# Retention in rounds: the order of a head's work on eight cores of a hybrid attention and retention layer

### Which function is being tuned?

```python
def step(s, inp):
    qb, kb, vb = inp                      # one chunk of 128 tokens
    inner = jnp.einsum('bhik,bhjk->bhij', qb, kb) * decay_in
    o = jnp.einsum('bhij,bhjv->bhiv', inner, vb) + jnp.einsum('bhik,bhkv->bhiv', qb, s) * q_dec
    s = s * chunk_dec + jnp.einsum('bhjk,bhjv->bhkv', kb * k_dec, vb)
    return s, o
...
orr = of + ob[:, ::-1]
orr = _layernorm(orr, LN_EPS).reshape(b, n, E_R) * p['ret_gn_g'].astype(F32)
orr = (orr.astype(x.dtype) * jax.nn.silu(zr)) @ p['w_pr']
```

### Which lines change?

The unit of order becomes a round. Round h holds all of head h's T, z, qt, kt, U, its aa0 and aa1, and of the head before it aa2, oo and ot; nine rounds cover eight heads. Each engine has its own table of a round (ROUND_PE, ROUND_ACT, ROUND_DVE, ROUND_POOL); an entry is a kind, a number and how many heads back it works. T 6 to 9 come first, then T 0 to 5.

Other parts of it:

- oo leaves the ring and goes to the state banks 7, 5 and 6; the other 25 units of a round share the ring of five.
- U has its products sorted: 19 of 128 stationary columns, then 11 of 64. It now waits also until nm of the head before is done.
- kt takes 128 stationary columns (q and k), and its copy uses the upper 64 partitions; krT and qpl have 128 partitions, krT's lower ones are zero (one more clearing by GpSimd), so that aa has 128 rows.
- The copies to stB are three entries of ScalarE: sp (two pieces, from stP), sf and sb. oo0 waits only for sp, oo1 and oo2 for all.
- c1 begins with stP and fin; c2 holds the last four steps alone. SyncE stores fin as soon as it is there.
- GpSimd loads WR of head h + 1 at the start of round h, once z2 of head h - 1 is done.

```diff
--- before.py
+++ after.py
@@ -202,8 +202,8 @@
     t.vr = [p3.alloc(f"vr{i}", [128, 20, 128], BF16) for i in range(2)]
     t.tzr = [p3.alloc(f"tzr{i}", [128, NQ_TOK], BF16) for i in range(2)]
     t.qdT = p3.alloc("qdT", [128, NQ_TOK], BF16)
-    t.qpl = p3.alloc("qpl", [64, NQ_TOK], BF16)
-    t.krT = p3.alloc("krT", [64, NQ_TOK], BF16)
+    t.qpl = p3.alloc("qpl", [128, NQ_TOK], BF16)
+    t.krT = p3.alloc("krT", [128, NQ_TOK], BF16)
     t.stS = p3.alloc("stS", [128, 8, 128])
     t.stP = p3.alloc("stP", [128, 2, 128])
     t.stB = p3.alloc("stB", [128, 12, 128], BF16)
@@ -1093,70 +1093,40 @@
 
 
 
-BIG_UNITS = tuple(("T", a) for a in range(10)) + (("z", 0), ("z", 1), ("z", 2))
-SMALL = ((("qt", 0), ("kt", 0)), (("U", 0),), (("qt", 1), ("kt", 1)), (("qt", 2), ("kt", 2)), (("aa", 0),), (("aa", 1),),
-         (("aa", 2),), (("oo", 0),), (("oo", 1),), (("oo", 2),), (("ot", 0),), (("ot", 1),), (("ot", 2),))
+
+ROUND_PE = (("T", 6, 0), ("aa", 2, 1), ("T", 7, 0), ("oo", 0, 1), ("T", 8, 0), ("T", 9, 0), ("T", 0, 0), ("oo", 1, 1),
+            ("T", 1, 0), ("ot", 0, 1), ("T", 2, 0), ("T", 3, 0), ("oo", 2, 1), ("qt", 0, 0), ("kt", 0, 0), ("T", 4, 0),
+            ("ot", 1, 1), ("T", 5, 0), ("aa", 0, 0), ("qt", 1, 0), ("kt", 1, 0), ("z", 0, 0), ("ot", 2, 1), ("z", 1, 0),
+            ("qt", 2, 0), ("kt", 2, 0), ("aa", 1, 0), ("U", 0, 0), ("z", 2, 0))
+ROUND_DVE = (("T", 6, 0), ("c2", 0, 1), ("aa", 2, 1), ("T", 7, 0), ("oo", 0, 1), ("T", 8, 0), ("T", 9, 0), ("T", 0, 0),
+             ("oo", 1, 1), ("T", 1, 0), ("ot", 0, 1), ("T", 2, 0), ("T", 3, 0), ("qt", 0, 0), ("oo", 2, 1), ("T", 4, 0),
+             ("ot", 1, 1), ("T", 5, 0), ("aa", 0, 0), ("qt", 1, 0), ("ot", 2, 1), ("qt", 2, 0), ("aa", 1, 0), ("c1", 0, 0))
+ROUND_ACT = (("T", 6, 0), ("sp", 0, 1), ("T", 7, 0), ("T", 8, 0), ("sf", 0, 1), ("T", 9, 0), ("sb", 0, 1), ("T", 0, 0),
+             ("nm", 0, 1), ("T", 1, 0), ("T", 2, 0), ("nm", 1, 1), ("T", 3, 0), ("qt", 0, 0), ("kt", 0, 0), ("T", 4, 0),
+             ("T", 5, 0), ("nm", 2, 1), ("qt", 1, 0), ("kt", 1, 0), ("z", 0, 0), ("z", 1, 0), ("qt", 2, 0), ("kt", 2, 0),
+             ("z", 2, 0))
+ROUND_POOL = (("load", 0, 0), ("oo", 0, 1), ("oo", 1, 1), ("dup", 0, 0), ("dup", 1, 0), ("oo", 2, 1), ("dup", 2, 0))
 NB3 = 5
+OO_BANK = (7, 5, 6)
+KD_AT = {6: 1, 7: 2, 8: 3, 9: 4, 0: 5, 1: 6, 2: 7, 3: 8, 4: 9, 5: 10}
+
+
+def rounds(table):
+    return [(kind, h - back, a) for h in range(9) for kind, a, back in table if 0 <= h - back < 8]
 
 
 def plan_retention():
 
     p = NS()
...
+    units = [ev for ev in rounds(ROUND_PE) if ev[0] != "U"]
+    turning = [ev for ev in units if ev[0] != "oo"]
+    p.unit = {ev: i for i, ev in enumerate(units)}
+    p.bank = {ev: i % NB3 for i, ev in enumerate(turning)}
+    p.bank.update({ev: OO_BANK[ev[2]] for ev in units if ev[0] == "oo"})
+    p.before = {ev: turning[i - NB3] for i, ev in enumerate(turning) if i >= NB3}
+    act, dve = rounds(ROUND_ACT), rounds(ROUND_DVE)
+    p.act_at = {ev: sum(e[0] in ("T", "z", "qt", "kt", "nm") for e in act[:i + 1]) for i, ev in enumerate(act)}
+    p.dve_at = {ev: sum(e[0] in ("aa", "ot") for e in dve[:i + 1]) for i, ev in enumerate(dve)}
     return p
 
 
@@ -1172,20 +1142,20 @@
         if kind in ("aa", "ot"):
             pe.wait_ge(s.b_dve, PLAN3.dve_at[kind, h, a])
         else:
-            pe.wait_ge(s.b_act, PLAN3.act_at["nm" if kind == "oo" else kind, h, a])
+            pe.wait_ge(s.b_act, PLAN3.act_at[kind, h, a])
 
 
 def pe_ret(nc, d, t, s):
     pe = nc.tensor
     PS = t.PS
-    for ev in PLAN3.pe:
+    for ev in rounds(ROUND_PE):
         kind, h, a = ev
         i = h % 2
         if kind != "U":
             wait_bank3(pe, s, ev)
             b = B3[ev]
         if kind == "T":
-            if a == 0:
+            if a == 6:
                 pe.wait_ge((s.wr_ld0, s.wr_ld1)[i], 16 * (h // 2 + 1))
             c0 = 0 if a < 6 else 64
             for t2 in range(2):
@@ -1207,31 +1177,35 @@
             ins.then_inc(s.r_pe, 1)
         elif kind == "kt":
             for c4 in range(4):
-                ins = pe.matmul(PS[0:64, b, c4 * 128:(c4 + 1) * 128], lhsT=t.qk[i][:, a * 4 + c4, 128:192], rhs=t.identb,
+                ins = pe.matmul(PS[:, b, c4 * 128:(c4 + 1) * 128], lhsT=t.qk[i][:, a * 4 + c4, 64:192], rhs=t.identb,
                                 start=True, stop=True)
             ins.then_inc(s.r_pe, 1)
         elif kind == "U":
             pe.wait_ge(s.kd, 10 * (h + 1))
-            pe.wait_ge(s.b_act, PLAN3.act_at["T", h, 9])
+            pe.wait_ge(s.b_act, PLAN3.act_at["T", h, 5])
             if h:
                 pe.wait_ge(s.stc, 10 * h)
+                pe.wait_ge(s.b_act, PLAN3.act_at["nm", h - 1, 2])
             for n in range(8):
                 pe.matmul(PS[:, 5, 0:128], lhsT=t.kd[i][:, 12 + n, :], rhs=t.vr[i][:, 12 + n, :],
                           start=(n == 0), stop=(n == 7))
             for n in range(4):
-                pb, sl = n % 2, n // 2
-                out = PS[:, 7, n * 128:(n + 1) * 128]
-                ty, tx = 2 * pb + 1 - sl, 2 * pb + sl
-                pe.matmul(out, lhsT=t.kd[i][:, ty, :], rhs=t.vr[i][:, ty, :], start=True, stop=True)
-                pe.matmul(PS[0:64, 7, n * 128:(n + 1) * 128], lhsT=t.kd[i][:, tx, 0:64], rhs=t.vr[i][:, tx, :],
+                tile = 2 * (n % 2) + 1 - n // 2
+                pe.matmul(PS[:, 7, n * 128:(n + 1) * 128], lhsT=t.kd[i][:, tile, :], rhs=t.vr[i][:, tile, :], start=True, stop=True)
+            for n in range(7):
+                b, c0 = 5 + (n + 1) // 4, (n + 1) % 4 * 128
+                pe.matmul(PS[:, b, c0:c0 + 128], lhsT=t.kd[i][:, 11 - n, :], rhs=t.vr[i][:, 11 - n, :], start=True, stop=True)
+            for n in range(4):
+                tile = 2 * (n % 2) + n // 2
+                pe.matmul(PS[0:64, 7, n * 128:(n + 1) * 128], lhsT=t.kd[i][:, tile, 0:64], rhs=t.vr[i][:, tile, :],
                           start=True, stop=True)
             for n in range(7):
                 b, c0 = 5 + (n + 1) // 4, (n + 1) % 4 * 128
-                pe.matmul(PS[:, b, c0:c0 + 128], lhsT=t.kd[i][:, 11 - n, :], rhs=t.vr[i][:, 11 - n, :], start=True, stop=True)
                 ins = pe.matmul(PS[0:64, b, c0:c0 + 128], lhsT=t.kd[i][:, 4 + n, 0:64], rhs=t.vr[i][:, 4 + n, :],
                                 start=True, stop=True)
             ins.then_inc(s.uu, 1)
         elif kind == "aa":
+            pe.wait_ge(s.stb0, 3)
             pe.wait_ge(s.b_act, PLAN3.act_at["kt", h, a])
             for c4 in range(4):
                 cols = slice((a * 4 + c4) * 128, (a * 4 + c4 + 1) * 128)
@@ -1241,7 +1215,8 @@
         elif kind == "oo":
             pe.wait_ge(s.b_dve, PLAN3.dve_at["aa", h, a])
             pe.wait_ge(s.qd, 3 * h + a + 1)
-            pe.wait_ge(s.stb, 4 * (h + 1))
+            pe.wait_ge(s.stc, 10 * h + 2 if a == 0 else 10 * (h + 1))
+            pe.wait_ge(s.stb, 4 * h + 2 if a == 0 else 4 * (h + 1))
             for c4 in range(4):
                 c = a * 4 + c4
                 out = PS[:, b, c4 * 128:(c4 + 1) * 128]
@@ -1260,14 +1235,14 @@
 def act_ret(nc, d, t, s):
     act = nc.scalar
     PS = t.PS
-    for ev in PLAN3.act:
+    for ev in rounds(ROUND_ACT):
         kind, h, a = ev
         i = h % 2
         if kind in ("T", "z", "qt", "kt"):
             b = B3[ev]
             act.wait_ge(s.r_pe, U3[ev] + 1)
         if kind == "T":
-            act.wait_ge(s.kd, 10 * h + a + 1)
+            act.wait_ge(s.kd, 10 * h + KD_AT[a])
             pv = PS[:, b, :].rearrange("p (t c) -> p t c", t=2)
             if a < 6:
                 act.activation(out=t.qk[i][:, a * 2:a * 2 + 2, :].rearrange("p t (b c) -> p t b c", b=3)[:, :, 0:3:2, :],
@@ -1280,16 +1255,19 @@
             act.activation(out=t.tzr[i][:, a * 512:(a + 1) * 512], in_=PS[:, b, :], func=AF.Silu).then_inc(s.b_act, 1)
         elif kind == "qt":
             act.wait_ge(s.qd, 3 * h + a + 1)
-            act.activation(out=t.qpl[:, a * 512:(a + 1) * 512], in_=PS[0:64, b, :], func=AF.Copy).then_inc(s.b_act, 1)
+            act.activation(out=t.qpl[:, a * 512:(a + 1) * 512], in_=PS[:, b, :], func=AF.Copy).then_inc(s.b_act, 1)
         elif kind == "kt":
-            act.activation(out=t.krT[:, a * 512:(a + 1) * 512], in_=PS[0:64, b, :], func=AF.Copy).then_inc(s.b_act, 1)
-        elif kind == "stb":
-            act.wait_ge(s.stc, 10 * (h + 1))
+            act.activation(out=t.krT[64:128, a * 512:(a + 1) * 512], in_=PS[64:128, b, :], func=AF.Copy).then_inc(s.b_act, 1)
+        elif kind == "sp":
+            act.wait_ge(s.stc, 10 * h + 1)
             if h:
                 act.wait_ge(s.r_pe, U3["oo", h - 1, 2] + 1)
             act.activation(out=t.stB[0:64, 1:4:2, :], in_=t.stP[0:64, :, :], func=AF.Copy).then_inc(s.stb, 1)
             act.activation(out=t.stB[64:128, 0:4:2, :], in_=t.stP[64:128, :, :], func=AF.Copy).then_inc(s.stb, 1)
+        elif kind == "sf":
+            act.wait_ge(s.stc, 10 * (h + 1))
```

(34 more changed lines are left out.)

### Where does the old version spend its time?

One profiled execution on the slowest core, in us unless ns is written; L12 is line 12 of the kernel. 1 busy time (PEld: TensorE's weight loads), 2 busy tenths in 40 slices (PEclk: granted clock), 3 DMA queues, 4 the chain that ended last, 5 costly groups with the idle time before them and its releaser, 6 DMA issues.

```text
span 1242.6 us, 26327 instructions; the slowest of 8 cores (1231.0 to 1242.6 us)
## 1 busy us (share of the span) xinstructions
PE 1021.4 (82%) x9205; PEld 642.9 (52%) x9296; DVE 550.1 (44%) x1480; ACT 571.8 (46%) x838; POOL 387.3 (31%) x552
## 2 busy tenths in 40 slices
PE   1355788899999989999987799889988279999993
PEld 1333545556565646465654676666666134444441
DVE  2244464654536363645442234444455311213674
ACT  1344446575565656565657345445555311121221
POOL 3123341331505051423310102222211258423556
PEclk8577899999999999999989899999999679999997
DMA  9995220201102020200020022212200268656954
GB/s 186 174 204 149 84 36 18 36 18 18 28 11 35 19 35 19 36 19 2 18 39 15 2 31 32 31 27 31 31 6 6 52 160 178 95 79 99 160 156 146
DMA packets 58032, 78.24 MB, mean 63 GB/s; under 512 B 5552, under 2 KB 48304, under 8 KB 57648
## 3 DMA queue, kind: packets, MB, share of 16 engines
q0 software_dynamic: 42640, 38.80, 22.5%
q1 hardware_dynamic: 13392, 37.30, 9.2%
q10 hardware_dynamic: 1872, 0.44, 0.2%
HBM read 103.80 MB, written 11.53 MB: 93 GB/s over the span
## 4 chain that ended last, share of the span: by engine, by line
PE 63%; DVE 9%; issue 9%; DMA 8%; ACT 6%; POOL 4%; DVEq 0%; ACTq 0%; POOLq 0%; SPq 0%
PE PS L1484 13%; PE PS L808 10%; PE PS L749 9%; PE PS L1194 8%; PE PS L787 6%; PE PS L746 5%; DMA s_wm<-w_mod 4%; PE PS L1199 3%; DMA s_WG<-wg 3%; ACT s_E L858 2%; DMA s_XT<-xs 2%; PE PS L1469 2%; DVE s_oa L995 1%; POOL s_Z L1583 1%; PE PS L818 1%
## 5 line engine op out<-in xcount | busy, mean ns | idle before, releaser
L858 ACT ACTIVATE s_E<-PS 128x1024 bf16<-128x1024 f32 x304 | 308.0, 1023 | 187.8 <-PE PS L787 187.5
L808 PE MATMUL PS<-s_vS,s_E 128*128 128x129 bf16 x2176 | 170.1, 221 | 15.4 <-ACT s_E L858 10.5
L808 PEld LDWEIGHTS PS<-s_vS,s_E 128*128 128x128 bf16 x2176 | 141.6, 98 | 66.2 <-issue 32.6
L749 PE MATMUL PS<-s_hTa,s_WA 128*128 128x512 bf16 x528 | 148.2, 388 | 5.1 <-issue 2.8
L1072 POOL TENSOR_TENSOR s_ss<-s_ss,s_eps 128x2 f32<-128x2 f32 x48 | 9.6, 201 | 324.1 <-DVE s_o L999 324.1
L787 PE MATMUL PS<-s_qT,s_kT 64*128 64x256 bf16 x1088 | 107.7, 277 | 0.0
L1484 PE MATMUL PS<-s_hTa,s_WG 128*128 128x512 bf16 x377 | 90.2, 392 | 20.2 <-DMA s_WG<-wg 19.9
L1194 PE MATMUL PS<-s_WR,s_hTa 128*128 128x256 bf16 x768 | 93.8, 278 | 7.9 <-ACT s_qpl L1283 6.7
L1194 PEld LDWEIGHTS PS<-s_WR,s_hTa 128*128 128x128 bf16 x768 | 73.3, 99 | 21.0 <-issue 9.0
L749 PEld LDWEIGHTS PS<-s_hTa,s_WA 128*128 128x128 bf16 x576 | 45.9, 99 | 60.9 <-issue 33.8
L1045 POOL TENSOR_TENSOR s_rs<-s_rs,s_ropeS 128x512 f32<-128x512 f32 x48 | 60.8, 1268 | 52.2 <-DVE s_rs L966 52.2
(11 more groups left out here) (181 smaller groups left out, 1814.4 us busy)
## 6 DMA issues: line engine op xcount, KB each, us to landing
s_WG<-wg POOLq DMA_DIRECT2D x16, 1024.0 KB, 10.5
s_XT<-xs SPq DMA_DIRECT2D x20, 512.0 KB, 8.2
s_WA<-wa POOLq DMA_DIRECT2D x8, 1024.0 KB, 10.1
...
s_WR<-wr POOLq DMA_DIRECT2D x8, 768.0 KB, 8.3
...
```

The lines of the kernel that those rows point to most:

```text
L749: ins = pe.matmul(PS[:, b, :], lhsT=W[:, x, c0:c0 + 128], rhs=hcols(t, x, a * 512, 512), start=(x == 0), stop=(x == 7))
L808: ins = pe.matmul(PS[:, 4 + qt, m * 256:m * 256 + 129], lhsT=E[:, m, j, qt * 128:(qt + 1) * 128], rhs=vap, start=(kp == 0 and j == 0 and m ...
L858: act.activation(out=t.E[gs % 3], in_=PS[:, b:b + 2, :].rearrange("p m (j q) -> p m j q", j=2), func=AF.Exp, scale=0.125).then_inc(s.ex, 1)
```

### What were the times without the change?

| what | value |
|---|---|
| median of 3 runs | 1244.4 us |
| lowest and highest | 1244.11, 1258.07 us |
| profiled execution, its own time | 1243.67 us |
| its span, slowest core | 1242.6 us |
| spans of the eight cores | 1231.0 to 1242.6 us |
| start and attention | up to 697 us |
| retention | 697 to 985 us |
| output stage | from 985 us |

### What was expected?

TensorE's own stream and short waits for its banks' readers bound the stage. 26.0 + 7x28.8 + 14.3 = 241.9 instead of 285.45 us saves 43.5: 1243.7 - 43.5 = 1200 us; forecast 1195 to 1211, wider range 1189 to 1221.

### Did it help?

Change in run time: -3.6%.

The changed kernel takes **1198.97 us** (median of 4 runs, 1198.45 to 1202.9), the kernel before, on the same chip, 1244.26 us. The ratio is 0.9642, 95% interval 0.9619 to 0.9664: 3.6% faster. Now and then an execution of either kernel takes some per cent longer, as the cores of one die are granted a lower clock; all ratios leave such executions out. The profiled execution has a span of 1197.5 us, on core 7.

What follows compares the result with a forecast made beforehand.

Steps and rivals of the forecast that it cites:

- (a): In each head's U, kt and aa: new shapes save 2.26 us in U and 1.0 elsewhere, leaving 26.7 of TensorE work.
- (b): One middle round in the new order, followed engine by engine: 26.7 us of work plus 2.1 of waits, 28.8 against 33.99.
- All three waits: TensorE's waits in a middle round: 0.54 us before oo0, 1.08 before oo1, 0.45 before ot2.
- the second wait: In a middle round, TensorE waits 1.08 us before oo1, which needs sb from ScalarE.
- (c): Round 0, without aa2, oo and ot but with 1.5 us for the clock low at the start: 26.0 us.
- (d): From the end of the last z to the load of WG: 14.3 us instead of 23.9, saving 9.6.
- the load behind it: Load of WG after the last root, 19.09 us on the chain: moves with the tail and keeps its length.
- Rival 3: New order's waits as long as the old: only shapes pay, 22 us, and the tail nothing; 1221 us, chance 0.04.
- Rival 4: TensorE's clock falls to 1.2 GHz at waits before oo0 and oo1; 1284 us with 12 us of work slowed; chance 0.02.

Runs made afterwards that it cites:

- Experiment 1: Changed kernel with U's products alternating between 128 and 64 stationary columns again; 1217.35 us, ratio 0.9806 to the kernel before.
- 5: Changed kernel with sf ahead of T8's read and sb ahead of T9's read on ScalarE; 1197.49 us, ratio 0.9648 to the kernel before.
- 6: Changed kernel with sb behind T0's reads on ScalarE; 1210.93 us, ratio 0.977 to the kernel before.
- Experiment 7: Changed kernel with the loads of WG 0 and 1 issued at the start of round 7, not after the last root; 1184.08 us, ratio 0.9541.
- experiment 3: Kernel before with the new shapes alone (U sorted, kt of 128 columns, aa of 128 rows), old order and banks; 1222.17 us, ratio 0.9837.
- experiment 9: Changed kernel with all old shapes (U alternating, kt of 64 columns, aa on 64 rows), new order and banks kept; 1227.85 us, ratio 0.9879.
- experiment 4: Changed kernel with oo in the ring of five banks and nm2 ahead of T5 on ScalarE; 1255.98 us, ratio 1.012 to the kernel before.

### Why was the prediction right, and where not?

**The time** (1200 us, measured 1199) and the sum: 26.0 + 7x28.8 + 14.3 = 241.9 us from the first projection to the load of WG; measured 26.75 (696.42 to 723.17) + 7x28.89 + 14.05 (925.37 to 939.42) = 243.0. The spans differ by 45.1 and the stretch by 42.4; the other 2.7 are outside it: this slowest core entered the stage 1.4 us earlier than that of before, and its output stage was 1.2 shorter. I had put that at nothing. So the stage saved 1.1 us less than forecast and the rest of the kernel 2.7 more: that the total came within 1 us is in part luck.

**(a) Shapes: right.** U in 1.89 us, forecast 1.87; qt with kt 0.45, aa 0.23, forecast 0.44 and 0.22. The work of a round is 28.89 - 1.95 = 26.9, forecast 26.7. Experiment 1 shows U's part as 2.2 us a round on the path. The clearing of krT's partitions 0 to 63 took 1.37 us (697.27 to 698.64), long before the first dup, and cost nothing. Experiment 1 also shows what I left out: the changes of shape cost in the clock as well.

**(b) The walk: right in its places, off in sizes.** All three waits are where I put them, by the releasers that I named: 0.52, 0.82, 0.61 us for 0.54, 1.08, 0.45. A sum of 1.95 for 2.1; the single errors, up to 0.26, partly cancel, and the work was 0.2 more than forecast, so the round's 28.8 for 28.89 is closer than its terms. Experiments 5 and 6 show that the second wait is set by the chain through sb, and that the next chain, T0's reads and nm0 before ot0, lay right under it. Here the walk missed: it had nm0 in time by 0.2 us, and it is 0.11 late. That is why 5 brought nothing.

**(c) The first round: the mis-sized term.** 1.5 us for the low clock; it was 2.2: T6 to T9, 64 products of 192 columns, took 7.41 us (696.42 to 703.83) instead of 5.24. The excess differs from core to core of this one execution, from 1.4 to 2.2, and this core has the largest; so it isn't a fixed price.

**(d) The tail: right.** 14.05 us for 14.3, and oo2 waited behind ot0 as walked. Experiment 7 shows that the load behind it stood whole on the path.

**The rivals.** Rival 3, that the order brings nothing, is refuted: the shapes alone give 21 us (experiment 3), order and banks alone 15 (experiment 9), both together 45. Most of the 9 us between 36 and 45 are the clock: four rounds of experiment 9 on its slowest core were 1.6 us longer by it and one of experiment 3 1.9, 8 us in all, an estimate.

**Rival 4's reason was judged wrongly**, though it didn't come: I argued from one round of one core that a wait of 1.91 us leaves the clock at 1.00, so that it falls only in long gaps. It had fallen in the old rounds too. On the core that I read, the T right behind head 0's alternating U takes 3.25 us instead of 1.92:

```profile
728.64 3.25 PE L1194 MATMUL PS<-s_WR,s_hTa 128*128 128x256 bf16 x16
```

From this U to the next it is 35.4 us instead of 33.9, and so on all eight cores. On cores 0 and 6 it fell a second time, behind another U, in a round of 35.7. Between 730 and 950 us the mean is 0.98 on these two, and 1.00 on all eight cores of the changed kernel (to 920); core 0 of the kernel before, then of the changed one:

```profile
730.00:950.00 220.00, 201.13 (x1839) 152.90 (x1839) 108.93 (x338) 110.37 (x263) 40.72 (x96) 0.98 0.15 24
```
```profile
730.00:920.00 190.00, 178.88 (x1862) 147.93 (x1873) 108.91 (x346) 118.30 (x277) 46.41 (x109) 1.00 0.18 28
```

In experiments 1, 3, 4, 6 and 9 it fell within rounds, behind alternating shapes or waits of 1.7 to 3.6 us. The change has little of either: no wait over 0.9 us and two changes of shape in U. In experiment 4 this loss is part of what made the kernel slower than the old one.

The page "TensorE: Matmul & The Clock Gate" of the Trainium skill (A second HAM failure mode: psum-queue depth-cycling) tells of a clock that goes back and forth where TensorE idles briefly between groups of products; experiment 4, granted 0.87 and 39.8 us in one round, 1.00 and 35.5 in the next, agrees with it.

On the slowest core one such fall, 1.5 us, is part of the 42.4 that the stage saved. Open: why the clock falls in some rounds and not in others that run alike.
